# Output projections by token tile, logits and expert choice by token tile, last rows by token tile, and an early constant

## What was changed

- The two projections are made in four pieces (tile and column half), and residual, norm, transposes and logits follow per token tile; the root of the mean square is taken from two half rows. The projection of tile 1 stands in the program between the steps of tile 0.
- The rows for the gather go to the other two PSUM areas, after the logits are turned back; the gather waits for their copies instead of for the PSUM pair.
- In the second block three DMA issues of ScalarE stand behind the row norms instead of ahead of them.
- After the last expert, gate and residual of all the earlier outputs are added ahead of the last scatter, and the last rows are scattered, added, normed and stored per token tile.
- Two constants for the roots are written first on GpSimd, with a semaphore of their own.
- The transposes of `p` stand ahead of the wait for the first block's experts, and a wait after each of six gain operations in `scaled_T` is left out.

```diff
-        step("mt0", "mt1", "wo0", "wo1", "ht0", "ht1", "rp1", "hb0", "rt1", "hb1", "rk1")
+        step("mt0", "mt1", "wo00", "wo01", "wo10", "ht10", "wo11", "rp10", "rt10", "ht11", "rp11", "rt11", "rk1")
...
             g = nc.gpsimd
+            link(g.memset(eps[:, 0:1], 1e-6))
+            link(g.memset(eps[:, 1:2], 1e-5))
+            pool.sem_inc(sem("eps_ready"), 1)
...
-            act.wait_ge(sem("constants_ready"), 1)
+            act.wait_ge(sem("eps_ready"), 1)
             table(ACT.Sqrt)
...
-            act.wait_ge(sem("resid_ready"), 1)
-            act.wait_ge(PD, done_value("wo1"))
-            rms(X, 0, "rms_ready", scr=r_at[:, 1024:2048])
+            def row_root(r, t, eps_col):
+                for h in range(2):
+                    c = 2 * t + h
+                    act.wait_ge(sem(f"resid{r}_half"), c + 1)
+                    link(s.activation(sq_rows[r], X[:, t, 512 * h:512 * h + 512], ACT.Square,
+                                      accum_out=half_s[:, c:c + 1]))
+                    if h == 0:
+                        link(s.activation(root_bias[:, t:t + 1], half_s[:, c:c + 1], ACT.Identity, scale=1.0 / D,
+                                          bias=eps[:, eps_col:eps_col + 1]))
+                link(s.activation(half_s[:, c:c + 1], half_s[:, c:c + 1], ACT.Sqrt, scale=1.0 / D,
+                                  bias=root_bias[:, t:t + 1]), f"root{r}_ready")
...
+            products("ptr")
+            freed(s.copy(pT, pair("ptr")[:, 0:512]), "ptr")
             for h in range(2):
                 products(f"p{h}")
                 freed(s.copy(XT[:, 4 * h:4 * h + 4], pair(f"p{h}")), f"p{h}")
-            products("ptr")
-            freed(s.copy(pT, pair("ptr")[:, 0:512]), "ptr")
...
-            act.wait_ge(sem("resid2_ready"), 1)
+            for t in range(NT):
+                row_root(2, t, 1)
...
                             ins = v.tensor_scalar(XT[:, kk], src, scale[:, kk:kk + 1], shift[:, kk:kk + 1], ALU.mult,
                                                   ALU.add)
-                        if k < 3:
-                            link(ins)
...
+            def turned_rows(r, t, scale, shift):
+                name = f"ht{r}{t}"
+                products(name)
+                src, dst = pair(name).rearrange("p (k s) -> p k s", k=KD), XT[:, :, P * t:P * t + P]
+                if shift is None:
+                    ins = v.tensor_tensor(out=dst, in0=src, in1=scale.unsqueeze(2).broadcast_to([P, KD, P]), op=ALU.mult)
+                else:
+                    for k in range(KD):
+                        ins = v.tensor_scalar(dst[:, k], src[:, k], scale[:, k:k + 1], shift[:, k:k + 1], ALU.mult, ALU.add)
+                freed(ins, name)
+                flag(f"h{r}_ready")
...
+            for h in range(2):
+                resid1(0, h)
+            normed_rows(1, 0, XN1)
+            resid1(1, 0)
+            turned_rows(1, 0, VT[:, 8:16], None)
+            resid1(1, 1)
+            logits_turned(1, 0)
+            normed_rows(1, 1, XN1)
+            logits(1, 0, lg1, rb1, 20)
+            link(v.tensor_copy(grp[:, 0, 0:4], lg1[:, 0, 0:4]))
+            top(grp, 0)
+            turned_rows(1, 1, VT[:, 8:16], None)
+            logits_turned(1, 1)
+            logits(1, 1, lg1, rb1, 20)
...
-            add_outputs(2, NE2, ACC)
-            dve.wait_ge(sem("outputs_added2"), NE2 + 2)
-            link(v.tensor_tensor(out=ACC, in0=ACC, in1=G12[:, 1].unsqueeze(1).broadcast_to([P, 2, D]), op=ALU.mult))
-            link(v.tensor_tensor(out=X, in0=X, in1=ACC, op=ALU.add), "moe2_added")
+            G2 = G12[:, 1]
+            link(v.tensor_tensor(out=ACC, in0=ACC, in1=G2.unsqueeze(1).broadcast_to([P, 2, D]), op=ALU.mult))
+            link(v.tensor_tensor(out=X, in0=X, in1=ACC, op=ALU.add))
             dve.wait_ge(sem("last_gain_loaded"), 16)
-            scale_rows(X, src=X)
+            def last_rows(t):
+                dve.wait_ge(sem("last_scattered"), t + 1)
+                for h in range(2):
+                    c = slice(512 * h, 512 * h + 512)
+                    link(v.scalar_tensor_tensor(out=ACC[:, t, c], in0=ps[2 + t][:, c], scalar=comb0[:, t, NE2:NE2 + 1],
+                                                in1=G2[:, c], op0=ALU.mult, op1=ALU.mult))
+                    link(v.tensor_tensor(out=X[:, t, c], in0=X[:, t, c], in1=ACC[:, t, c], op=ALU.add), "resid3_half")
+            def out_rows(t):
+                dve.wait_ge(sem("root3_ready"), t + 1)
+                root = half_s[:, 2 * t + 1:2 * t + 2]
+                link(v.reciprocal(root, root))
+                link(v.scalar_tensor_tensor(out=X[:, t], in0=X[:, t], scalar=root, in1=growF, op0=ALU.mult,
+                                            op1=ALU.mult), "out_ready")
...
+            def out_and_logits(r, kind, w, xT, src, rows, n):
+                lin_rows(f"{kind}00", w[0], xT, 0)
+                lin_rows(f"{kind}01", w[1], xT, 0)
+                lin_rows(f"{kind}10", w[0], xT, 1)
+                turn_rows(r, 0, src)
+                lin_rows(f"{kind}11", w[1], xT, 1)
+                logits(r, 0, rows)
+                rows_back(0)
+                logits_back(r, 0, n)
+                turn_rows(r, 1, src)
+                logits(r, 1, rows)
+                logits_back(r, 1, n)
+                rows_back(1)
```

More of the change, by code:

```diff
@@ L130, in build @@
         AT1 = r_mix.rearrange("p (k t) -> p k t", k=KD)
+        XN1 = MRG1
+        sq_rows = {1: r_big[:, 0:512], 2: r_u[:, 1536:2048], 3: XN[:, 0, 0:512]}
         gateB = [sg, xbcP.rearrange("p c t -> p (c t)")[:, 2048:3072].rearrange("p (t n) -> p t n", t=2)]
@@ L281, in build @@
         step("a0", "a1", "yt0", "yt1", "b0", "md8", "md9", "b1")
-        step("mt0", "mt1", "wo0", "wo1", "ht0", "ht1", "rp1", "hb0", "rt1", "hb1", "rk1")
+        step("mt0", "mt1", "wo00", "wo01", "wo10", "ht10", "wo11", "rp10", "rt10", "ht11", "rp11", "rt11", "rk1")
         n_s1 = len(seq)
-        step("p0", "p1", "ptr", "pg0", "pp0", "pg1", "pp1")
+        step("ptr", "p0", "p1", "pg0", "pp0", "pg1", "pp1")
         step("md10", "md11", "md4", "md5")
@@ L288, in build @@
         step("bt0", "g20", "bt2", "y00", "y01", "g21", "bt1", "y20", "y21", "y10", "y11")
-        step("nt2", "nt3", "no0", "no1", "h20", "h21", "rp2", "hb2", "rt2", "hb3", "rk2")
+        step("nt2", "nt3", "no00", "no01", "no10", "ht20", "no11", "rp20", "rt20", "ht21", "rp21", "rt21", "rk2")
         last_step_of_item = dict(q="q", k="k", v="v", z0="z0", z1="z1", x0="x0", x1="x1", x2="x2", woa="a1", ga0="ga0",
-                                 ga1="ga1", wob0="b0", gb0="gb0", wob1="b1", gb1="gb1", wo0="wo0", wo1="wo1",
+                                 ga1="ga1", wob0="b0", gb0="gb0", wob1="b1", gb1="gb1", wo0="wo10", wo1="wo11",
                                  pg0="pg0", pg1="pg1", pp="pp1", qa="qa", kva="va", qb="qb", kb="kb", vb="vb",
-                                 qc="qc", kvc="kc", kvs="vsl", kvw="vwn", cw0="c0", cw1="c0", w2o0="no0", w2o1="no1")
+                                 qc="qc", kvc="kc", kvs="vsl", kvw="vwn", cw0="c0", cw1="c0", w2o0="no10", w2o1="no11")
         for i in range(12):
@@ L389, in build @@
         ss_s = st[:, 36:52]
+        half_s, root_bias = ss_s[:, 0:4], ss_s[:, 8:10]
         m16 = st[:, 52:68].rearrange("p (t n) -> p t n", t=NT)
@@ L538, in _ @@
             sp.wait_ge(sem("ssd_gated"), 1)
-            sp.wait_ge(sem("h2_ready"), 1)
+            sp.wait_ge(sem("h1_ready"), NT)
             for s, (c0, n) in enumerate(starts):
@@ L620, in _ @@
             link(g.memset(ones, 1.0))
-            link(g.memset(eps[:, 0:1], 1e-6))
-            link(g.memset(eps[:, 1:2], 1e-5))
             link(g.memset(r_wr1[:, KD * 20:KD * 20 + 12], 0.0))
             g.memset(xbcP[:, :, 0:3], 0.0).then_inc(sem("constants_ready"), 1)
-            for name in ("mt1", "no1"):
+            for name in ("ht11", "no11"):
                 pool.wait_ge(PD, done_value(name))
@@ L737, in _, with rows_back @@
                 freed(s.copy(AT1[:, 4 * t:4 * t + 4], pair(f"mt{t}")), f"mt{t}")
-            act.wait_ge(sem("resid_ready"), 1)
-            act.wait_ge(PD, done_value("wo1"))
-            rms(X, 0, "rms_ready", scr=r_at[:, 1024:2048])
-            table(ACT.Exp)
[L743 to L749, removed]
+            def row_root(r, t, eps_col):
[9 more added lines that the diff above has]
+                                  bias=root_bias[:, t:t + 1]), f"root{r}_ready")
+            def rows_back(r):
+                for t in range(NT):
+                    act.wait_ge(sem("rows_back"), 2 * (r - 1) + t + 1)
+                    link(s.copy(HT[:, t], ps[2 + t]), "HT_ready")
+            for t in range(NT):
+                row_root(1, t, 0)
+            table(ACT.Exp)
+            rows_back(1)
             act.wait_ge(sem("route_exp"), 1)
@@ L893, in _ @@
                 .then_inc(sem("last_gain_loaded"), 16)
-            rms(X, 1, "rms_ready", scr=r_at[:, 1024:2048])
             table(ACT.Exp)
```

(133 more changed lines are left out.)

## The program it belongs to

```python
# first block: 4 groups of 4 experts, 2 of one group are chosen
x = x + merged @ w_out
h = rms_norm(x, ffn_norm_g)          # eps 1e-6
group_logits, expert_logits = h @ w_rg + b_rg, h @ w_re + b_re
x = x + experts_chosen(h)            # 16 experts
# ... a gated projection of p is added, and a norm follows
# second block, modulated by c
x = x + g1 * (merged @ w_out)
h = rms_norm_2(x, norm2_g) * (1.0 + sc2) + sh2     # eps 1e-5
logits = h @ router_w + router_b     # 32 experts
top_v, top_e = lax.top_k(logits, 4)
x = x + g2 * moe_ffn(h)
return rms_norm_2(x, final_g)
```

## The kernel as it stood

| what | value |
|---|---|
| time, median of 3 runs | 2244.49 us (2244.12 to 2249.08) |
| profiled execution, its own time | 2264.11 us |
| span of the profile | 2261.8 us |
| TensorE busy | 1965.1 us, 87% of the span |
| VectorE busy | 561.4 us, 25% |
| ScalarE busy | 380.1 us, 17% |
| chain that ended last | PE 72%, DMA 16%, issue 4%, DVE 4%, ACT 3% |
| mean granted TensorE clock | 0.925 |

### Profiler output for the unedited kernel

How to read it: one execution, slowest core, us unless ns; L and a number is a source line. 1 busy time by engine, 2 the same in 40 slices (tenths; PEclk the granted TensorE clock), 3 DMA queues, 4 the chain that set the end, 5 groups by cost and what they waited for, 6 DMA issues and landing times.

```text
span 2261.8 us, 26769 instructions
## 1 busy us (share of the span) xinstructions
PE 1965.1 (87%) x9952; PEld 1057.7 (47%) x9953; DVE 561.4 (25%) x1068; ACT 380.1 (17%) x666; POOL 8.4 (0%) x25
## 2 busy tenths in 40 slices
PE   7979987999999998999968789889988878778786
PEld 5565644666654766654433244344434333233333
DVE  3443342122124102442222121121121222122213
ACT  1022201121222002332011110010111111111101
POOL 1000000000000000000000000000000000000000
PEclk9978988999999997999979899999999888999888
DMA  8851352899993535122339997879799999999970
GB/s 278 323 185 38 112 176 84 292 376 373 373 378 108 191 125 186 38 75 74 150 116 415 416 416 293 331 295 390 313 416 414 416 414 415 415 406 416 414 312 19
DMA packets 175449, 620.84 MB, mean 274 GB/s; under 512 B 12216, under 2 KB 21090, under 8 KB 142478
## 3 DMA queue, kind: packets, MB, share of 16 engines
q1 hardware_dynamic: 175038, 616.95, 70.3%
q10 hardware_dynamic: 208, 0.67, 0.1%
HBM read 616.55 MB, written 1.05 MB: 273 GB/s over the span
## 4 chain that ended last, share of the span: by engine, by line
PE 72%; DMA 16%; issue 4%; DVE 4%; ACT 3%; POOL 0%; ACTq 0%; DVEq 0%; SPq 0%; POOLq 0%
DMA ring<-exp_w 16%; PE pairs L1580 15%; PE pairs L1928 9%; PE pairs L1567 7%; PE pairs L1831 5%; PE pairs L1914 3%; PE pairs L2043 3%; PE pairs L2015 3%; PE pairs L1994 3%; PE pairs L2006 3%; PE pairs L1615 3%; PE pairs L1860 3%; PE pairs L1980 2%; PE pairs L1658 2%; PE pairs L1931 2%
## 5 line engine op out<-in xcount | busy, mean ns | idle before, releaser
L1928 PE MATMUL pairs<-ring,r_at 128*32 128x512 f32 (+2 forms) x1856 | 318.2, 682 | 101.2 <-issue 50.3
L1928 PEld LDWEIGHTS pairs<-ring,r_at 128*32 128x32 f32 (+2 forms) x1856 | 89.8, 129 | 302.5 <-issue 301.2
L1580 PE MATMUL pairs<-ring,x_T 128*128 128x512 f32 (+1 forms) x480 | 182.8, 537 | 2.5 <-ACT r_big L807 1.1
L1567 PE MATMUL pairs<-x_T,ring 128*128 128x256 f32 x656 | 153.6, 393 | 8.0 <-DVEq L936 6.6
L1994 PE MATMUL pairs<-ring,r_big 128*32 128x512 f32 (+1 forms) x896 | 122.8, 595 | 36.8 <-issue 36.8
L1567 PEld LDWEIGHTS pairs<-x_T,ring 128*128 128x128 f32 x656 | 126.4, 196 | 32.7 <-issue 8.0
L2043 PE MATMUL pairs<-r_at,r_big 128*128 128x512 f32 x264 | 135.0, 659 | 5.2 <-issue 3.9
L2015 PEld LDWEIGHTS pairs<-r_big,r_mix 128*128 128x128 f32 x1056 | 124.9, 194 | 18.0 <-issue 18.0
L1299 DVE TENSOR_SCALAR r_big<-r_u,rank 128x128 f32 x66 | 15.9, 284 | 456.2 <-PE pairs L1928 431.3
L1580 PEld LDWEIGHTS pairs<-ring,x_T 128*128 128x128 f32 x480 | 84.6, 193 | 94.3 <-issue 92.2
L2015 PE MATMUL pairs<-r_big,r_mix 128*128 128x128 f32 x1056 | 125.2, 278 | 2.4 <-DVE r_big L1299 2.4
(11 more groups left out here) (337 smaller groups left out, 1943.3 us busy)
## 6 DMA issues: line engine op xcount, KB each, us to landing
ring<-exp_w SPq DMA_DIRECT2D x192, 2048.0 KB, 20.8
ring<-w_in SPq DMA_DIRECT2D x23, 2048.0 KB, 8.9
ring<-w_gate SPq DMA_DIRECT2D x16, 2048.0 KB, 11.5
ring<-w_up SPq DMA_DIRECT2D x16, 2048.0 KB, 13.8
ring<-w_down SPq DMA_DIRECT2D x16, 2048.0 KB, 9.5
ring<-mod_w SPq DMA_DIRECT2D x12, 2048.0 KB, 13.5
ring<-w_out SPq DMA_DIRECT2D x4, 2048.0 KB, 7.9
ring<-w_branch SPq DMA_DIRECT2D x3, 2048.0 KB, 8.0
```

The costliest lines, as they stand in the source:

```text
L1567: ins = mm(out[:, ct], w[:, k, c0 + P * ct:c0 + P * ct + P], xT[:, k], start=(k == 0), stop=(k == nk - 1 and bias is None))
L1580: ins = mm(out[:, t, 0:n], xT[:, k, P * t:P * t + P], w[:, k, c0:c0 + n], start=(k == 0), stop=(k == nk - 1 and bias is None))
L1928: ins = mm(out, stat(k), w_[:, k % 2, 512 * q:512 * q + 512], start=(k == 0), stop=False)
```

## Forecast, written ahead of the run

The prediction took the kernel as bound at four places by a serial chain, not an engine. Terms of 6.5, 9.5, 8, 3 and 2 us sum to 29, less 2: 2244.5 - 27 = 2217.5 us, 2209 to 2229 in 8 of 10 cases.

## Timing with the edit

New time over old: 0.9854, so faster.

| what | before | after |
|---|---|---|
| time, median of 4 runs each | 2244.3 us | 2212.59 us (2210.27 to 2217.29) |
| ratio, 95% interval | | 0.9854 (0.9833 to 0.9876) |
| profiled execution, its own time and span | 2264.11, 2261.8 us | 2213.77, 2210.8 us |
| first product of the first block | 19.93 us | 16.24 us |
| TensorE busy | 1965.1 us, 87% | 1934.8 us, 88% |

The change saves 31.7 us. The two profiles differ by 51.0 us, so one of them isn't typical, and stretches have to be compared one by one.

The account below looks back on a forecast made before the run.

Parts of the forecast that it names:

- The cut passes on: At the four changed places, with transfers at a quarter share, whatever is cut should pass on to everything behind it.
- First block, 6.5 us of 23.4: First projection's last product to first gather: one tile's work remains, row transposes move behind the logits; 6.5 of 23.4 us gone.
- The projection itself stays at 27.7 us: First block's output projection: its time stays at 27.7 us, as it was full.
- Second block, 9.5 us: Same stretch in the second block: same cuts, plus three ScalarE DMA issues ahead of the squares; 9.5 of 28.5 us gone.
- Gate and residual move into VectorE's wait of 23.1 us; 8 us: End: both operations, 2.29 us each, move into the wait ahead of the last scatter; final steps overlap by tile; 8 us.
- Start, 3 us; p and gains, 2 us: Start: constants come first, about 3 us saved; p's transposes moved ahead and gain operations without waits, perhaps 2 us.
- The 2 us that the sum took off for lower clocks and waits: Taken off the summed saving: 2 us for gathers still at a lower clock and waits between the interleaved tiles.
- The feared way to the other side: Both projections: VectorE's order stalls TensorE through PSUM pairs, late ring slots delay expert loads; near 2252 us; slower had 0.02.

## Looking back

### Why the prediction was right, and where it missed

The forecast was 2217.5 us in a range from 2209 to 2229, and 2212.59 was measured, 31.7 us below the kernel before. The main cause is that serial stretches, in which the engines waited for each other, became shorter, and that the cut passed on whole. The largest are the ones around the two output projections, where transfers ran at a quarter share: from the projection's start to the experts' first gather it went from 51.1 to 42.7 us in the first block and from 56.2 to 45.4 in the second. With these two alone put back, their row copies and DMA issues with them, the kernel took 2234.5 us, a ratio to before of 0.9943 against 0.9854, so they bring some 20 of the 31.7 us (each of the two ratios is known to 4 to 5 us); the traces say 19.2. What the start and the end bring is read from the traces alone.

**"The cut passes on."** Right. The changed stretches of the two profiles sum to 30.5 us, beside 31.7 in the times (28 to 37 by the interval): 3.7 up to the first product, 8.4 and 10.8 around the projections, 2.2 ahead of the gate products that follow the first experts, 0.8 in the gains of the second block's first norm, and 4.6 at the end. No stage behind them gave it back. The other 20 us by which the two profiles differ are no gain: the unchanged kernel, profiled again, came to 2242.0 instead of 2261.8 us, with every changed stretch alike within 0.2 us and the long ones shorter by 3 to 9 us.

**"First block, 6.5 us of 23.4."** The mechanism was right, and the size too small. The stretch fell by 9.6 us to 13.8. The square of half a tile (0.73 us instead of 2.34 for both tiles), one gain operation instead of eight (1.24 instead of 4.13 from first to last), logits of one tile (0.69 instead of 1.93), and the rows turned back that left the chain (1.59) do most of it. What the estimate didn't have is the clock: eight transposes took 1.11 us at a granted clock of 1.00 where they had taken 1.98 at 0.50, since TensorE comes to them sooner after the projection. The Trainium skill, page "TensorE: Matmul & The Clock Gate", section "What's actually happening", says that the gate gives half rate or full by how busy the array has been of late; these traces agree, with those two values. The clock is only a part of the 3.1 us by which the estimate was short; which other part was put too low can't be told, as it gave no price for each.

**"The projection itself stays at 27.7 us."** Missed: it took 28.9, as one tile's transposes (0.87 us) moved into it. The other 0.3 comes with them, as the four pieces without transposes between them took 27.70. The net gain of the first block is thus 8.4 us.

**"Second block, 9.5 us."** It was 10.8 net. ScalarE's DMA issues ahead of the squares (four of them, from three lines, where the forecast counted three) had put the squares 2.8 us behind the residual; in the kernel before with them alone moved behind the squares, the stretch took 24.9 instead of 28.5 us, though the time (ratio 0.9994, 0.9976 to 1.0012) can't resolve it. How the rest comes about is told by a kernel in which tile 0's transposes and gains stand behind the whole projection: it took 2216.0 us, 3.4 above the changed one, with intervals that overlap; its trace has 4.8 us more, 1.75 of them in a projection that began at the lower clock. So the steps it kept, one tile's work left behind the last product and the rows for the gather turned back later, carry most of the gain, and weaving the transposes into the projection adds little. Those two weren't taken apart by a run.

**"Gate and residual move into VectorE's wait of 23.1 us; 8 us."** This step failed. VectorE takes its waits in order, and the loop's last wait, for ScalarE's copy of the expert's output, stood ahead of the moved operations. They began at 2193.99 us, with the last scatter (2194.12), and held up its additions until 2198.64. The end fell from 21.35 to 16.7 us, by 4.65 instead of 8. With that wait moved to the head of the loop's body they were done 14.5 us ahead of the scatter, and the end took 14.25 us: a saving of 7.1, near the 8 that the forecast had meant. This is read from the trace; the time, 2210.3 us, lies within the scatter of the changed kernel's. For the two operations the trace has 2.29 us each; the Trainium skill, page "VectorE: DVE Perf Modes", section "The TRN2 errata — SBUF-src ops pay a fixed extra latency per instruction", gives (N+151)/0.96 ns for a float32 tensor_tensor add, which is 2291 ns for 2048 elements; the trace agrees for the residual's add, and the gate's multiplication took the same.

**"Start, 3 us; p and gains, 2 us."** The squares began at 5.93 instead of 8.99 us, when x had landed, and the first product came 3.7 us sooner, 0.8 of it by gain operations without waits. Ahead of the gate products the new place of p's transposes and a higher clock saved 2.2 us, the second gains 0.8. Together 6.6 instead of 5. Only some 0.7 of the 2.2 us is there in every trace: from ScalarE's copies of the last expert's output to the first gate product it took about 12.1 us in three traces with the old order, and 10.0, 10.0, 11.3 and 11.5 us in four with the new. The two of 10.0 us are those in which the transposes of `X` ran at the full clock. The rest of the 2.2 us is thus the clock of one execution and not sure to the change.

The 2 us that the sum took off for lower clocks and waits weren't needed; the excess of the two blocks (3.2 us) and of the start (1.6) and the lack at the end (3.3) partly cancel, and that part of the closeness is luck. The feared way to the other side, PSUM pairs that stall TensorE inside the projection, didn't come: it was busy for all of the 28.86 us in the first block and of the 28.84 in the second. Nor did the expert loads come late: the stretch of the first block's experts, 279.7 us before, took 277.7.

### What to carry to other kernels

Where a stretch is a chain over all rows, cut it into row tiles such that only the last tile's part stays behind the last product; here most of the gain was there already without weaving the first tile's products into TensorE's stream. An operation moved "into an engine's idle time" only lands there if no wait that ends the idle time stands ahead of it in that engine's program: look in the trace at what ended the idle time, and put that wait behind the operation if the operation doesn't need it. Before a profile of before and one of after are subtracted, compare the stretches that the change leaves alone.

### What the runs showed of the hardware

- Two executions of one unchanged kernel differed by 19.8 us in span (2261.8 and 2242.0) at mean granted clocks of 0.925 and 0.936, nearly all of it in stretches with short idle times between TensorE's products; at 27.7 us the projections, without such gaps, were alike to 0.1 us. The Trainium skill, page "TensorE: Matmul & The Clock Gate", section "What's actually happening", calls the count of slow products at a kernel's start "run-variable" for one and the same kernel; no run here shows that for the start, where both executions have a granted clock of 1.00 up to the first product, but further on they differ in this way.
- The clock didn't fall at once when TensorE stopped. Behind the full-speed projection eight transposes ran at 2.4 GHz (granted 1.00, 1.11 us) after 3 us in which TensorE had only small products, and at 1.2 GHz (granted 0.50, 1.98 us) after 6.0 us idle.
- The idle time just ahead doesn't settle the level. Ahead of the first block's gate products, in four kernels that are alike there, 16 transposes came after 2.29 us idle each time; they took 1.94 and 1.97 us at a granted clock of 1.00 in two traces, and 3.42 and 3.63 us at 0.56 and 0.53 in the other two. In one kernel a projection, too, began at 0.50 and took 29.45 instead of 27.70 us, behind code that is the same in the changed kernel.
- A DMA issue in ScalarE's program held it for 0.43 to 1.14 us in the chain of waits of the kernel before, 2.5 us for the four in a row. The squares behind them began 2.8 us behind the residual, and 0.1 us behind it once the issues stood behind the squares.
